# GpSimd's order in the expert loop: scatter and down weights first, then gate and up weights

**Trace summary.** One profiled execution on the slowest core, in us unless ns is written; L12 is line 12 of the kernel. 1 busy time (PEld: TensorE's weight loads), 2 busy tenths in 40 slices (PEclk: granted clock), 3 DMA queues, 4 the chain that ended last, 5 costly groups with the idle time before them and its releaser, 6 DMA issues.

```text
span 1777.9 us, 27419 instructions; the slowest of 8 cores (1681.4 to 1777.9 us)
## 1 busy us (share of the span) xinstructions
PE 1256.8 (71%) x8725; PEld 710.5 (40%) x8725; DVE 782.7 (44%) x1221; ACT 674.5 (38%) x1079; POOL 607.4 (34%) x635
## 2 busy tenths in 40 slices
PE   5997766666664599879678655779788888888300
PEld 2442222222221245445344244556556656656200
DVE  0727888888882234445352421222222222322144
ACT  1356777777772134233332111222222222222133
POOL 4120000000000144343546532455454545544443
PEclk9999789898897799989788877889899989989755
DMA  9967999999945799957775179877788678777598
GB/s 144 146 78 85 114 109 107 117 108 119 107 62 90 141 149 126 128 79 113 143 104 116 44 154 257 186 187 232 206 206 193 227 197 214 208 215 174 119 245 226
DMA packets 73305, 265.51 MB, mean 149 GB/s; under 512 B 37002, under 2 KB 38794, under 8 KB 55824
## 3 DMA queue, kind: packets, MB, share of 16 engines
q0 software_dynamic: 46816, 169.94, 63.7%
q1 hardware_dynamic: 26352, 93.82, 15.9%
HBM read 553.68 MB, written 120.13 MB: 379 GB/s over the span
## 4 chain that ended last, share of the span: by engine, by line
PE 37%; DMA 22%; issue 13%; DVE 12%; ACT 6%; another core or an unknown queue 4%; POOL 3%; SPq 1%; DVEq 1%; ACTq 0%; POOLq 0%
PE ps L540 7%; DMA arena<-wd,arena 7%; PE ps L577 5%; PE ps L379 5%; DMA arena<-yrows 5%; PE ps L584 4%; DMA x1rows<-arena 4%; DVE arena L831 4%; PE ps L436 3%; PE ps L520 3%; DVE arena L834 3%; DVE arena L822 2%; DMA arena<-pay 2%; PE ps L444 2%
## 5 line engine op out<-in xcount | busy, mean ns | idle before, releaser
L540 PE MATMUL ps<-arena 128*128 128x512 bf16 (+1 forms) x760 | 205.3, 419 | 62.4 <-DMA arena<-wd,arena 54.5
L584 PE MATMUL ps<-arena 128*128 128x160 bf16 (+1 forms) x2016 | 156.7, 229 | 27.8 <-issue 19.2
L577 PE MATMUL ps<-arena 128*128 128x160 bf16 (+1 forms) x2016 | 158.2, 232 | 14.5 <-issue 9.8
L1062 DVE TENSOR_TENSOR arena<-ps,arena 128x320 bf16<-128x320 f32 (+1 forms) x126 | 57.7, 458 | 247.0 <-PE ps L584 124.5
L577 PEld LDWEIGHTS ps<-arena 128*128 128x128 bf16 x2016 | 138.4, 101 | 51.5 <-issue 38.6
L584 PEld LDWEIGHTS ps<-arena 128*128 128x128 bf16 x2016 | 135.4, 99 | 33.9 <-issue 32.8
L395 PE MATMUL ps<-arena 128*128 128x512 bf16 (+1 forms) x320 | 112.4, 412 | 40.4 <-ACT arena L637 25.0
L540 PEld LDWEIGHTS ps<-arena 128*128 128x128 bf16 (+1 forms) x760 | 73.9, 104 | 150.5 <-issue 93.5
L420 PE MATMUL ps<-arena 128*128 128x512 bf16 (+1 forms) x160 | 60.6, 404 | 100.5 <-ACT arena L656 100.3
L1114 POOL DMA_DIRECT2D wcp<-wg x22 | 11.6, 529 | 336.2 <-DMA wcp<-wd 293.4
L436 PE MATMUL ps<-arena 128*128 128x512 bf16 x512 | 124.5, 399 | 1.4 <-ACTq L343 1.4
(11 more groups left out here) (201 smaller groups left out, 2273.1 us busy)
## 6 DMA issues: line engine op xcount, KB each, us to landing
arena<-wcp SPq DMA_DIRECT2D x66, 1024.0 KB
wcp<-wg POOLq DMA_DIRECT2D x22, 1024.0 KB, 38.1
wcp<-wu POOLq DMA_DIRECT2D x22, 1024.0 KB, 47.4
wcp<-wd POOLq DMA_DIRECT2D x22, 1024.0 KB, 55.9
arena<-yrows POOLq DMA_DIRECT2D x32, 512.0 KB, 17.8
arena<-wg POOLq DMA_DIRECT2D x10, 1024.0 KB
arena<-wu POOLq DMA_DIRECT2D x10, 1024.0 KB
arena<-wd POOLq DMA_DIRECT2D x10, 1024.0 KB
```

The source lines that it names most:

```text
L540: t = pe.matmul(bank(6 + hh)[0:r1 - r0, :], lhsT=hT[m % 2][:, k, r0:r1], rhs=wslot[slot(m)][2][:, k, hh * 512:(hh + 1) * 512], start=(k == ...
L577: t = pe.matmul(bank(2 + 2 * q)[:, d * BASE:d * BASE + nr], lhsT=wg_[:, k, (2 * q + d) * 128:(2 * q + d + 1) * 128], rhs=xgT[n % 2][:, k, ...
L584: t = pe.matmul(bank(3 + 2 * q)[:, d * BASE:d * BASE + nr], lhsT=wu_[:, k, (2 * q + d) * 128:(2 * q + d + 1) * 128], rhs=xgT[n % 2][:, k, ...
```

**Old kernel.**

| | us |
|---|---|
| median of 3 runs | 1761.23 (1757.04 to 1772.11) |
| the profiled execution, its time | 1779.44 |
| its span (core 1, the slowest) | 1777.9 |
| PE busy | 1256.8 (71%) |
| DVE, ACT, POOL busy | 782.7, 674.5, 607.4 |
| chain that ended last: PE, DMA, issue | 37%, 22%, 13% |
| L540 (down products): busy, and idle before them | 205.3, 62.4 |
| L577 and L584 (gate, up): idle before them | 14.5, 27.8 |

**Task.**

```python
top_vals, top_idx = lax.top_k(sel_logits, TOP_K_IN_GROUP)
...
for g in range(N_GROUPS):              # 4
    for e in range(EXPERTS_PER_GROUP): # 8
        h = jax.nn.silu(xt @ w_eg[g, e]) * (xt @ w_eu[g, e])   # 1024 -> 512
        y = y + (h @ w_ed[g, e]) * combine[:, g, e, None]      # 512 -> 1024
```

**Modification.** In GpSimd's expert loop the block that waits for tile n-1's up products and issues gate and up weights moves behind the block that scatters tile n-2 and issues the down weights of its slot's successor. Nothing else differs.

```diff
@@ -1265,13 +1265,6 @@
                     load_idxo(tiles[n + 5][1])
-                if 1 <= n <= NTL:
-                    nxt = n - 1 + (2 if n == 1 or tiles[n - 1][0] == "o" else 4)
-                    if n == 1:
-                        nxt = 3
-                    if nxt < NTL:
-                        pool.wait_ge(s_eu, 2 * n)
-                        load_gate_up(nxt)
                 if n >= 2:
                     m = n - 2
                     ix, _, e_ = idx_of(m)
@@ -1285,6 +1278,13 @@
                     nxt = 3 if m == 0 else m + (2 if tiles[m][0] == "o" else 4)
                     if nxt < NTL:
                         load_down(nxt)
+                if 1 <= n <= NTL:
+                    nxt = n - 1 + (2 if n == 1 or tiles[n - 1][0] == "o" else 4)
+                    if n == 1:
+                        nxt = 3
+                    if nxt < NTL:
+                        pool.wait_ge(s_eu, 2 * n)
+                        load_gate_up(nxt)
```

**Predicted.** The prediction took TensorE as nearest to a limit in the expert stage, interrupted mostly by one wait, for down weights. Its sum was 1761.2 - 54.5 + 59 + 4 = 1770 us, 8 in 10 between 1728 and 1797 us.

**Outcome.** The edit cost 6.5% of the run time.

The changed kernel took 1882.36 us (median of 4 runs, 1866.5 to 1896.02) against 1766.67 us before (median of 4 runs, one more than in the table ahead of the prediction): a ratio of 1.065 (95% interval 1.046 to 1.085). Ratios here leave disturbed executions out, so they can differ a little from the quotient of two medians. The profiled execution took 1890.69 us; its slowest core is core 6, with a span of 1889.1 us.

What follows compares the result with a forecast made beforehand.

Steps and rivals of the forecast that it cites:

- The change removes the nine waits for down weights, 54.5 us.: Expert stage, TensorE's down products: issuing the overflow tile's down load before the direct gate and up loads removes 54.5 us.
- The direct down load, moved ahead of the overflow tile's gate load, makes a new wait, nine times.: Before overflow tiles' gate products: three direct loads queue ahead, a new wait of 6.6 us, nine times, +59 us.
- the third load: Direct down load in GpSimd's queue: at 8.2 us per direct load, the three would end at about 1452.
- the base tile's end: On TensorE, when the next overflow tile wants gate weights: about 1435.7 + 1.8 (tail products) + 7.9 (base tile) = 1445.4.
- On the other 22 pairs, gate and up go out 4 to 5 us later; an estimate of 0.2 us each adds 4.: Overflow gate and up loads of the other 22 tile pairs go out behind two scatters; estimated cost 4 us.
- The rival that the prediction named: Third direct load faster or not blocking small loads: nine waits go unreplaced, 1707 us; faster by over 1%: 0.24.

**Why the prediction was wrong.**

The prediction was 1770 us, no change; the kernel took 1882 us, a ratio of 1.065 (1.046 to 1.085) to the kernel before.

The main cause (a base tile is an expert's first 160 rows, an overflow tile up to 128 more, and they alternate): the iterations that scatter a base tile now put three things ahead of the overflow tile's gate and up loads, which have the least time of all loads, for all overflow tiles share one weight slot. These are GpSimd's wait for the evacuation of the base tile's last 32 rows, two scatters, and for nine experts a direct down load in the same queue. With only the other half of the change, the iterations that scatter an overflow tile, the kernel took 1766.2 us, a ratio of 0.987 (0.972 to 1.001). With the wait for the evacuation added to that in all iterations that scatter a base tile, the ratio was 1.032 (1.022 to 1.042); with the nine direct down loads moved ahead in its stead, and the wait before these nine alone, it was 1.014 (1.005 to 1.023); with the wait and the scatters but no direct down load ahead, 1845.1 us beside 1790.7 us for the kernel before on the same chip; and with all of it 1.065. The waits before the overflow tiles' gate products rose from 6 to 180 us on the die whose cores have waits alone, and the expert stage from 556 to 687 us there, from 607 to 720 us on the other. (On that other die of each profile part of the lost time shows as gaps within groups of sixteen products and not as waits; "with gaps" and "without gaps" below name the two dies.)

- "The change removes the nine waits for down weights, 54.5 us." Right as to the waits: 59.6 us became 0.5. It is no gain of that size, though. In the kernel that has this half alone, 53.5 us of waits for gate weights stand at the same nine places and 32.9 us for down weights at others. The direct loads' time in the queue was not removed, only what waits behind them was exchanged.
- "The direct down load, moved ahead of the overflow tile's gate load, makes a new wait, nine times." The mechanism was right and the size was off: 6.6 us each, 59 us in sum predicted; 15.2 us each, 137.1 in sum measured without gaps (9.5 us each on the other die). In microseconds of waits this is the term with the largest miss. The prediction let the base tile end 18.0 us after the direct gate load's issue and the third load land after 24.6 us. On core 0 of the changed kernel the base tile ended after 12.7 us, the third load landed after 25.7 and the overflow tile's gate products began after 27.3 (means of nine). Most of the miss is the base tile's end. The prediction counted it from 1435.7, the moment at which GpSimd issued a gate load, and added the tail products; but that issue had been held up, and on TensorE of the same core the tail products ran from 1432.99 and the base tile began at 1434.83, not at 1437.5 (start, us, instruction):

```profile
1432.99 1.90 PE L540 MATMUL ps<-arena 128*32 128x512 bf16 x8
1434.83 1.28 PE L577 MATMUL ps<-arena 128*128 128x160 bf16 x16
```

  A base tile also took 7.9 us only by rows of a core with gaps, and 6.6 us without; and the direct loads go out 2.9 us after the overflow tile's start in place of 0.6, as GpSimd has a scatter and a down load to issue first. The third load, alone in the queues before (1.02 MB in 6 us), now shares the DMA engines with SyncE's load of weights that were copied to bf16 earlier (1.42 MB in 12 us), which the base tile's end releases.
- "On the other 22 pairs, gate and up go out 4 to 5 us later; an estimate of 0.2 us each adds 4." This is the step that failed outright. The lateness was about right (from 1.0 us ahead of the base tile's start to 4.3 us behind it), the 0.2 us had no row under it. A base tile takes 6.6 us on TensorE, so the time from the load's issue to its use fell from 7.6 to 2.3 us, and the tile then waited 1.9 us on average. Measured: 42.7 us of waits in place of 5.0 without gaps, nearly ten times the 4 us of the sum; and on the other die 27.8 us of such waits in place of 4.0, and gaps over 0.3 us within groups, 83 us over the stage where they were 40, with those in the first gate group of overflow tiles grown from 2 to 35 us. The scatters moved ahead alone (with the wait for the evacuation before them), with no down load moved, gave a ratio of 1.023 (1.012 to 1.034).
- The clock wasn't in the sum. TensorE stood still up to 18 us at a time; the granted clock of the stage fell from 0.94 to 0.86 without gaps, and sixteen gate products after such a wait took 1.86 us in place of 0.9.
- The rival that the prediction named (the third load is faster, or doesn't hold back the loads behind it, 1707 us) is false for this kernel: the third load was no faster (25.7 us after the first one's issue, 24.6 predicted), and a gate load that moves almost nothing landed 19.1 us after its issue. With the direct down loads alone moved ahead it looked true (ratio 0.999, 0.992 to 1.005), since there the wait for down weights lets the queue catch up, and its time is paid once, not twice.

Not settled: what makes the gaps within groups on one die of each profile, and so how much of the loss there is the queue's and how much theirs. The steps from kernel to kernel are not independent either; they are effects in the order in which they were added, and some compare kernels that ran on two chips.

**What to carry to other kernels.**

When an issue order is changed, ask for each load how much time lies between its issue and its use, and keep the load with the least at the front; here it was the one for the slot that all overflow tiles share, and a mere wait put before it on the issuing engine took the ratio from 0.987 to 1.032, where direct loads of 1 MB put before it nine times took it to 1.014 (in the stage of the cores without gaps the order is the other way, 19 us against 45). A wait that ends because a queue runs empty is seldom removed by moving one load ahead: count the queue's time over the whole period, and look at what is then behind it. And an "about 0.2 us" for a shift of 4 to 5 us, where a load has 7.6 us from issue to use, wants a row, not a guess. So does a time of one engine that stands for another's: an issue on GpSimd is not the end of a tile on TensorE.

**What the hardware showed that was not expected.**

- A direct load of 1 MB took about 6 us when its queue had the DMA engines alone (1.02 MB in 6 us, share 100.3%), and the same queue moved 1.42 MB in 12 us when SyncE's queue ran beside it (shares 55.7% and 44.5%).
- The same order of loads shows in two ways: with one long wait (15.2 us each) on one die, and with shorter waits (9.5 us) plus products that start 0.4 to 1.7 us apart within their groups on the other. In the kernel with only the wait for the evacuation added, those gaps (over 0.3 us) came to 94 to 125 us per core on cores 4 to 7, and to 0.4 us on cores 0 to 3. That the gaps come from the late load is a reading, not shown.
